# A gating unit and an attention bias table placed beside the query, key and value projections

**Trace summary.** One profiled execution on the slowest core, in us unless ns is written; L12 is line 12 of the kernel. 1 busy time (PEld: TensorE's weight loads), 2 busy tenths in 40 slices (PEclk: granted clock), 3 DMA queues, 4 the chain that ended last, 5 costly groups with the idle time before them and its releaser, 6 DMA issues.

```text
span 3695.4 us, 41321 instructions
## 1 busy us (share of the span) xinstructions
PE 3333.0 (90%) x17728; PEld 2698.8 (73%) x17728; DVE 1421.2 (38%) x1934; ACT 1155.6 (31%) x1683; POOL 1.2 (0%) x6
## 2 busy tenths in 40 slices
PE   6886888999998888899998988879999979989998
PEld 5765777777876676777786865668887867668876
DVE  2743433343332533344334137341222444352223
ACT  3414443222234434332223116231112333242222
POOL 0000000000000000000000000000000000000000
PEclk9998989999999999999999989989999989999999
DMA  3211223674231023176621220112222103023332
GB/s 114 68 64 57 80 80 85 174 186 137 86 114 66 12 69 114 35 193 161 179 95 63 69 64 1 58 46 57 69 58 69 63 22 104 34 80 102 93 103 74
DMA packets 408885, 313.82 MB, mean 85 GB/s; under 512 B 23160, under 2 KB 357560, under 8 KB 408448
## 3 DMA queue, kind: packets, MB, share of 16 engines
q1 hardware_dynamic: 407440, 305.72, 28.0%
q10 hardware_dynamic: 1264, 5.47, 0.4%
HBM read 309.01 MB, written 2.15 MB: 84 GB/s over the span
## 4 chain that ended last, share of the span: by engine, by line
PE 49%; DVE 4%; ACT 2%; issue 1%; SPq 0%; DMA 0%; DVEq 0%; ACTq 0%
PE ps L329 15%; PE ps L330 14%; PE ps L331 14%; DVE arena L652 1%; PE ps L2600 1%; PE ps L2240 1%; PE ps L2562 1%; PE ps L1533 1%; DVE hT_lo L664 1%; SPq L2445 0%; PE ps L2519 0%; PE ps L1519 0%; DVE X L981 0%; DVE arena L980 0%; DVE w_lo L288 0%
## 5 line engine op out<-in xcount | busy, mean ns | idle before, releaser
L288 DVE TENSOR_TENSOR w_lo<-raw,w_hi 128x1024 fp32r<-128x1024 f32 (+2 forms) x462 | 534.5, 1199 | 894.5 <-ACT w_hi L276 894.3
L276 ACT CAST w_hi<-raw 128x1024 fp32r<-128x1024 f32 (+2 forms) x462 | 453.3, 1032 | 703.5 <-PE ps L331 511.3
L329 PE MATMUL ps<-hT_hi,w_hi 128*128 128x512 f32 (+1 forms) x1616 | 570.7, 353 | 8.8 <-DVE hT_lo L664 6.5
L330 PE MATMUL ps<-hT_lo,w_hi 128*128 128x512 f32 (+1 forms) x1616 | 566.4, 351 | 0.0
L331 PE MATMUL ps<-hT_hi,w_lo 128*128 128x512 f32 (+1 forms) x1616 | 565.6, 350 | 0.0
L329 PE MATMUL ps<-xT_hi,w_hi 128*128 128x512 f32 x1024 | 423.2, 413 | 35.8 <-DVE arena L694 27.3
L330 PE MATMUL ps<-xT_lo,w_hi 128*128 128x512 f32 x1024 | 403.7, 394 | 0.0
L331 PE MATMUL ps<-xT_hi,w_lo 128*128 128x512 f32 x1024 | 401.9, 392 | 0.0
L329 PE MATMUL ps<-w_hi,hT_hi 128*128 128x512 f32 x904 | 361.0, 399 | 40.3 <-DVE w_lo L288 18.7
L330 PE MATMUL ps<-w_lo,hT_hi 128*128 128x512 f32 x904 | 355.9, 394 | 0.0
L331 PE MATMUL ps<-w_hi,hT_lo 128*128 128x512 f32 x904 | 355.6, 393 | 0.0
(11 more groups left out here) (327 smaller groups left out, 3661.0 us busy)
## 6 DMA issues: line engine op xcount, KB each, us to landing
scratch_sb<-in_ada_w SPq DMA_DIRECT2D x96, 512.0 KB, 4.1
raw<-in_ffn_w_in SPq DMA_DIRECT2D x88, 512.0 KB, 6.4
raw<-in_ffn_w_gate SPq DMA_DIRECT2D x44, 512.0 KB, 4.0
raw<-in_ffn_w_up SPq DMA_DIRECT2D x44, 512.0 KB, 5.2
raw<-in_ffn_w_out SPq DMA_DIRECT2D x20, 1024.0 KB, 5.0
raw<-in_ffn_w_down SPq DMA_DIRECT2D x20, 1024.0 KB, 5.0
raw<-in_ev_w_in SPq DMA_DIRECT2D x16, 1024.0 KB, 5.3
raw<-in_xa_w_kv SPq DMA_DIRECT2D x16, 1024.0 KB, 5.2
```

Source lines behind the costliest of these rows:

```text
L276: act.copy(self.split_chunk(c)[0][:, half], self.raw_chunk(c)[:, half]).then_inc(self.split_hi, 1)
L288: ins = dve.tensor_tensor(lo[:, half], self.raw_chunk(c)[:, half], hi[:, half].bitcast(F32), ALU.subtract)
L329: pe.matmul(out, w[0], x[0], start=first, stop=False)
L330: pe.matmul(out, w[0], x[1], start=False, stop=False)
```

**Timings so far.**

- median of 3 runs: 3703.68 us
- profiled execution, its own time: 3697.24 us
- its span: 3695.4 us
- mean granted TensorE clock: 0.959
- PE busy: 3333.0 us (90%)
- DVE busy: 1421.2 us (38%)
- ACT busy: 1155.6 us (31%)
- PE on the chain that ended last: 49% of the span

**Task.**

```python
def ab_mixer(h, hc):                       # h: 512 tokens, hc: 256 context tokens
    uv, q, k, v = split([h; hc] @ w_in)    # widths 1024, 512, 512, 512
    u, va = split(gelu(uv))                # the gating unit: 512 and 512 wide
    va = rmsnorm(va, norm_w)
    gate = einsum('gpq,bnqgc->bnpgc', sgu_w, va in chunks of 128 tokens, 4 groups) + sgu_b
    a = u * gate
    # neighbourhood attention: 8 heads of 64, 8 rows of a grid 64 wide, window of 16 columns
    s = q @ k_window * 64**-0.5 + rel_bias[:, row_idx][:, :, col_idx]
    s = where(col_mask, s, -1e30)
    b = softmax(concat([s, q @ k_ctx])) @ concat([v_window, v_ctx])
    return concat([a, b]) @ w_out          # the context tokens attend to the context only
```

**Change tried.** The projections of `q`, `k` and `v` become a lane of 22 groups (16 and 6) that uses banks 2 to 7. The gating unit's norm is placed at positions 0 to 3 of the lane, its products at 3 to 6, with banks 0 and 1. Then ScalarE's queue issues the loads of the mask and of the bias rows, the latter into `table` itself, which lies over `va`, `wT`, `bb` and the buffers of the unit. `na_table` is placed at positions 13 to 19, with banks 0 and 1, and overwrites each part of `table` with its flipped form. `early_loads` is a helper that was there before: a join on the engines, and one DMA per pair on ScalarE's queue.

```diff
-def sgu(k, A_tables, uT, va, rows):
+def sgu(k, A_tables, uT, va, banks, span):
...
-    @block.sync
-    def _(sp):
-        k.join(sp, "pe", "dve", "act", "pool")
-        for dst, src in rows:
-            sp.dma_start(dst, src).then_inc(k.bias_landed, 16)
...
         for t in range(TALL):
             act.activation(junk, va[:, t, :], ACT.Square, accum_out=ss[:, t:t + 1]).then_inc(*s_sq.up(1))
             act.wait_ge(*s_sq(t + 1))
+            k.share("act", (t + 1) / 8)
...
+        k.share("act", 1)
...
         k.join(dve, "pe", "dve", "act", "pool")
+        k.share("dve", 0.75)
         dve.wait_ge(*s_rstd(2))
...
+        k.share("dve", 1)
...
+    @block.tensor
+    def _(pe):
+        k.share("pe", 1)
+
+    k.lane.span = span
...
-    pipeline(k, "sgu", len(parts), mm, evac, 0, owner=lambda g: "dve")
+    pipeline(k, "sgu", len(parts), mm, evac, 0, owner=lambda g: "dve", banks=banks)
...
-def na_table(k, table, cmask, hankel):
+def na_table(k, table, cmask, banks):
+
+    w = WIN * GRID_W // 2
+    s_flipped, s_added = stage_sems(k, "na_table", "pe:flipped", "dve:added")
...
-    @block.sync
-    def _(sp):
-        k.join(sp, "pe", "dve", "act", "pool")
-        sp.dma_start(cmask, k.ins["colmask"]).then_inc(*s_mask.up(16))
+    n = 2 * HEADS8
+    bank = lambda g: k.ps[:, banks[g % 2], 0:w]
+    half = lambda g: table[:, g // 2, g % 2 * WIN // 2:(g % 2 + 1) * WIN // 2, :]
...
-        pe.wait_ge(k.bias_landed, 16 * 2 * HEADS8)
-        for h in range(HEADS8):
-            for c in range(2):
-                g = 2 * h + c
-                if g >= 8:
-                    pe.wait_ge(*s_added(g - 7))
-                pe.matmul(k.ps[:, g % 8, 0:w // 2], k.flip64, hankel[:, h, c * w // 2:(c + 1) * w // 2],
-                          start=True, stop=True).then_inc(*s_flipped.up(1))
+        for g in range(n):
+            if g >= 2:
+                pe.wait_ge(*s_added(g - 1))
+            pe.matmul(bank(g), k.flip64, half(g).rearrange("p j c -> p (j c)"), start=True, stop=True).then_inc(*s_flipped.up(1))
+            k.share("pe", (g + 1) / n)
...
-        dve.wait_ge(*s_mask(16))
-        for g in range(2 * HEADS8):
+        for g in range(n):
             dve.wait_ge(*s_flipped(g + 1))
...
+            dve.tensor_tensor(half(g), bank(g).rearrange("p (j c) -> p j c", j=WIN // 2),
+                              ap(cmask, 0, [[0, WIN // 2], [1, GRID_W]]), ALU.add).then_inc(*s_added.up(1))
+            k.share("dve", (g + 1) / n)
...
 def ab_mixer(k, W):
...
-    project_feature(k, "abq", W["ab_qk"], 1024, lambda m, a, b: (q if m < 4 else kk_)[:, m % 4, a:b], (0, ALL),
-                    scale=lambda m: 0.125 if m < 4 else 1.0)
-    project_token(k, "abv", W["ab_v"], 1, lambda i, t: v[:, t, :], list(range(TALL)))
-    H = Arena(k, k.scratch_sb[:])
-    hankel = H(HEADS8, WIN * GRID_W)
-    sgu(k, (wT, bb, tmp, junk), uT, va, na_rows(k, hankel))
     A.at = at
     table, cmask, diag = A(HEADS8, WIN, GRID_W), A(GRID_W), A(3, 2, P)
-    na_table(k, table, cmask, hankel)
-    H.at = 0
+    lane = Lane(k)
+    low, high = (0, 1), (2, 3, 4, 5, 6, 7)
+    project_feature(k, "abq", W["ab_qk"], 1024, lambda m, a, b: (q if m < 4 else kk_)[:, m % 4, a:b], (0, ALL),
+                    scale=lambda m: 0.125 if m < 4 else 1.0, lane=lane, banks=high)
+    project_token(k, "abv", W["ab_v"], 1, lambda i, t: v[:, t, :], list(range(TALL)), lane=lane, banks=high)
+    lane.span = (0, 3)
+    sgu(k, (wT, bb, tmp, junk), uT, va, low, (3, 6))
+    early_loads(k, "na", [(cmask, k.ins["colmask"])] + na_rows(k, table.rearrange("p h j c -> p h (j c)")))
+    lane.all_to(13)
+    lane.span = (13, 19)
+    na_table(k, table, cmask, low)
+    lane.end()
+    H = Arena(k, k.scratch_sb[:])
```

More of the change, by code:

```diff
@@ L187, in __init__ @@
         self.target = []
-        self.bias_landed = ctx.enter_context(nc.semaphore("bias_landed"))
         self.squared = set()
@@ L2492, in na_rows @@
             for h in range(HEADS8) for b in range(2)]
-def na_table(k, table, cmask, hankel):
-    w = WIN * GRID_W
-    s_mask, s_flipped, s_added = stage_sems(k, "na_table", "dma:mask", "pe:flipped", "dve:added")
+def na_table(k, table, cmask, banks):
+    w = WIN * GRID_W // 2
+    s_flipped, s_added = stage_sems(k, "na_table", "pe:flipped", "dve:added")
     block = k.block
-    @block.sync
-    def _(sp):
-        k.join(sp, "pe", "dve", "act", "pool")
-        sp.dma_start(cmask, k.ins["colmask"]).then_inc(*s_mask.up(16))
+    n = 2 * HEADS8
+    bank = lambda g: k.ps[:, banks[g % 2], 0:w]
+    half = lambda g: table[:, g // 2, g % 2 * WIN // 2:(g % 2 + 1) * WIN // 2, :]
     @block.tensor
@@ L2512, in _ @@
         k.join(pe, "pe", "dve", "act", "pool")
-        pe.wait_ge(k.bias_landed, 16 * 2 * HEADS8)
-        for h in range(HEADS8):
-            for c in range(2):
-                g = 2 * h + c
-                if g >= 8:
-                    pe.wait_ge(*s_added(g - 7))
-                pe.matmul(k.ps[:, g % 8, 0:w // 2], k.flip64, hankel[:, h, c * w // 2:(c + 1) * w // 2],
-                          start=True, stop=True).then_inc(*s_flipped.up(1))
+        for g in range(n):
[3 more added lines that the diff above has]
+            k.share("pe", (g + 1) / n)
+    @block.scalar
+    def _(act):
+        k.share("act", 1)
     @block.vector
```

**Outcome.** Change in run time: -0.4%.

In the runs that timed both kernels the changed one took 3685.02 us (median of 5, 3684.19 to 3689.81) against 3699.94 us (median of 5, 3698.35 to 3703.89): a ratio of 0.996, interval 0.9946 to 0.9975. The kernel is 14.9 us faster, and the interval stays clear of 1. The profiled executions have spans of 3683.0 and 3695.4 us, 12.4 us apart, at the same mean clock of 0.959.

What follows compares the result with a forecast made beforehand. TensorE was taken to set the time: of the 39.7 us gap, 12.3 (flips), 7.1 (unit) and 2.8 (exposed) leave 17.5; minus 3.7 of new waits, about 14 us won. Forecast 3690 us, range 3682 to 3698.

Steps and rivals of the forecast that it cites:

- The unit's own chain hides beside the copies: Behind the projections: the gating unit's chain runs in the shadow of the 16 bias copies, about 20.6 us with their landing.
- The sum: Gap before the attention: 17.5 us left after moved work and exposed rest, minus 3.7 of new waits, about 14 us won.
- what stays exposed: Behind the projections after the change: 1.9 us of evacuation and about 0.9 us of issue remain, 2.8 us.
- the new waits: In and before the projections: waits for banks, norm and scalings, and VectorE give back 3.7 us of the 17.5.
- The 7.1 us: Between projection groups: the unit's 48 products still cost TensorE 7.1 us, kept because their weight loads fill 7.0 us.
- the extra wait for a bank: Start of the projections: bank 2 instead of 0 puts two more evacuations of 0.6 us first, 1.2 us.
- The norm and the scalings: In the projections: ScalarE's norm and VectorE's six scalings need about as long as their three groups, 1 to 2 us wait.
- The two banks and the busy VectorE: In the projections: flips and unit have two banks in place of eight, with VectorE busy on splits, 1 us.
- The case for slower: ScalarE's load issues take 2.1 us each, weight split and landing come some 18 us late: 3706 us; slower by over 0.2%: 0.05.

**Why the forecast of 3690 us held, and which of its steps did not.**

**The main cause.** The kernel became 14.9 us faster (3685.02 against 3699.94 us) because a gap behind the projections was closed: two chains that stood there in parallel, the bias copies and the gating unit, and behind them the flips (the TensorE products that reverse the bias rows), now run beside the projections. From the last projection product at 2181.2 us to the attention at 2220.9 there had been 39.7 us; now there are 2.2. In exchange TensorE does the moved products between those of the projections, 12.0 us of flips and 5.4 of the unit, and waits 2.4 us more there. What is won is time in which TensorE had been idle or at a lower clock: it had been idle for 16.7 of the first 23.8 us of the gap, and had then done the flips in 15.0 us at a mean clock of 0.82.

Taking one of the two parallel chains away wins nothing. With only the unit moved the kernel took 3706.68 us against 3699.23, slower by 7.5 us; with 15 of the 16 copies left out and the unit and the flips in their old places it took 3700.1 against 3698.03, no faster. The flips began 23.1 us behind the projections in the first case, 23.8 in the second, and 23.8 in the kernel before: the two chains were within about a microsecond of each other. What the copies and the flips would win if they alone were moved was not run; the table lies over the unit's buffers, so this layout does not allow it.

**"The unit's own chain hides beside the copies": wrong.** The forecast let the copies alone set the time up to the flips. The path was taken from the chain of waits, which named the 16 copies, their landing at 2203.8 us and then 1.2 us of issue. The unit's last evacuation ended at 2204.80, and the first flip came at 2205.01. The unit was the later of the two by 1.0 us. The sum was not hurt, since the change removes both; a forecast for the copies alone would have failed.

**What the attention's start gains: forecast 13.8 us, measured 17.4.** The start moved from 2220.88 to 2203.50 us. The forecast took from the gap 12.3 us for the flips and 7.1 for the unit's products, then what stays exposed and the new waits. Measured, the 32 flip instructions take 12.0 us (16 pairs of 0.75 us) and the unit's 48 take 5.4 (four times 0.89 and four times 0.45). The 7.1 us had been measured in a stretch at a granted clock of 0.66, and keeping it because weight loads filled 7.0 us was the mistake: at 1.00 the same weight loads take 6.3 us in all and overlap their neighbours. What stays exposed behind the projections was 2.2 us (forecast 2.8), and the extra wait for a bank 1.0 (forecast 1.2). The norm and the scalings cost TensorE nothing (forecast 1 to 2 us). The two banks and the busy VectorE cost one wait of 1.4 us (forecast 1).

**What the forecast left out: 4.8 us given back inside the attention.** From its first product to the last wide logits the attention took 77.5 us before and 82.3 after. The sum had the attention unchanged. Before the change the flips had stood directly ahead of it, and its first 10 us ran at a granted clock of 1.00; afterwards a wait of 2.2 us stands there, and the first 10 us ran at a mean of 0.53. With three spare products in that wait the clock stayed at 1.00, the attention took 79.1 us, and the kernel 3681.84 us against 3686.03 for the changed kernel beside it. So 3.2 of the 4.8 us are the clock at the start. The other 1.6 us are one step some 60 us later, where the granted clock is also lower (0.83 against 1.00 over 10 us). That step stands in every profile of a kernel with the unit moved (twice where only the unit is moved), and in neither profile of a kernel with the unit in its old place. So it needs neither the moved copies nor the moved flips; its cause was not found.

**The total was right by two errors that nearly cancel, which is luck.** The start came 3.6 us better than the sum, and the attention lost 4.8 us that the sum did not have. That leaves 12.6 us (17.4 - 4.8), and the spans of the profiled executions differ by 12.4; the sum had said about 14. The medians differ by 14.9, as the profiled execution of the kernel before (3697.24 us) lay 2.7 us below its median. The 3690 us itself was about 14 us below the 3703.68 us known then for the kernel before; two more runs brought its median to 3699.94, which is most of the 5 us between 3690 and the measured 3685.

**The case for slower: did not come.** It needed ScalarE to take 2.1 us for each of the loads that it now issues, so that it came late to the next split of weights. It took 1.02 us each, 16.4 us for the 16, and the weights of the next chunk were split 3.7 us before TensorE took them up.

**What to carry to other kernels.**

When one wait is ended by two parallel chains, compare where each ends before giving either of them a price: a wait for several semaphores is put down to one of them, and a short "issue" behind it can be the other. Work taken out of a gap and put between dense products is to be priced at the full clock, and what it costs is its own TensorE time. Then ask what stood ahead of the next stage: where it starts thinly, a short wait just ahead of it can cost it the clock. Here 2.2 us of wait cost another 3.2 us inside the attention, and filling the wait with spare products won these back.

**What the runs showed of the hardware.**

- A wait of 2.2 us followed by the thin start of the attention took the granted clock from 1.00 (2.4 GHz) to 0.50 (1.2 GHz) for about 9 us. The same thin start behind dense products, 7.00 us of products in 10 us with evacuations by VectorE between them, kept 1.00. The Trainium skill, TensorE: Matmul & The Clock Gate, section Loop structure matters more than you think, says of a copy out of PSUM between dense groups, where the next matmuls follow immediately, that it "doesn't break PE warmth". The filled wait agrees: products run on beside the 1.9 us of copies, and the clock stays at 1.00. In the changed kernel nothing follows for 2.2 us and then only thin work, and the clock falls (a mean of 0.53).
- Inside the attention an idle time of TensorE of about 1.8 us was followed by a clock of 0.50 for about 3 us in the changed kernel, and by 1.00 at the same place in the kernel before. What decides it was not found.
- Three spare products of 0.75 us each, put into that wait, made the kernel 4.2 us faster (3681.84 against 3686.03), though they compute nothing that is used.
- The unit's 48 products of 128 columns in float32 took 7.1 us at a clock of 0.66 and occupied 5.4 us of the path at 1.00.
